# FFN causal convolution in a decoder block: from matmuls with diagonal matrices to multiply-adds on the vector engine

## The chip, the cores and the metric

The kernel runs on the 8 NeuronCores of one Trainium2 chip. Each core works alone on 4 of the 32 sequences; there is no exchange between cores. The metric is the device time of the slowest core in microseconds (us). Engines are named as the profile names them: PE (TensorE, matmuls), DVE (vector), ACT (scalar, activations), POOL (GpSimd), SP (DMA issue). PSUM is the memory that PE writes, in 8 banks of 128 partitions by 512 float32; SBUF is the working memory.

## What is computed

One hybrid decoder block on x of 32 x 2048 x 1024. The first half (a gated 31-tap convolution beside sliding-window attention, merged by gates) isn't touched. The second half is a gated feed-forward layer with a 3-tap causal convolution over time, for each of 5632 channels by itself:

```python
h = rms_norm(x, ln_ffn_pre[l])
up = causal_depthwise_conv(h @ w_up[l], ffn_dw_w[l], ffn_dw_b[l])   # width 3
f_gate, f_val = jnp.split(up, 2, axis=-1)
z = jax.nn.silu(f_gate) * f_val
x = x + rms_norm(z @ w_down[l], ln_ffn_post[l])
```

So with p = h @ w_up, channel by channel: up[t] = w2 p[t] + w1 p[t-1] + w0 p[t-2] + b.

## The kernel before, in words

**Tiles.** A core's 4 sequences of 2048 are cut in 16 tiles of 512 tokens, four to a sequence. Tiles 0, 4, 8 and 12 are the first of a sequence (`first`). For each tile the phases run in the order A1, B, A2, C, D, E (loop at the end of `build_program`). Activations are held with channels on the 128 partitions and the 512 tokens along the free dimension.

**Order of the work.** Every helper (`MM`, `ACT`, `STT`, `TT`, `TS`, `CP`, `DMA`) appends one operation to the list of its engine; each engine runs its list strictly in that order. `Prog.op` (L50) finds the dependences by key: an operation waits, by semaphore, for the last writer of what it reads, and for the readers of what it writes. Two details matter. DVE, ACT and POOL are "strict": they wait by semaphore for their own earlier operations too, where one depends on the other. And an operation that reads a PSUM bank also waits for the readers of that bank on other engines.

**PSUM.** `next_bank` (L348) hands out banks 0 to 3 in turn. Banks 4 and 7 serve the transposes.

**Phase E (L737), the feed-forward half.** It has 11 units of four chunks; a chunk is 128 of the 5632 channels. Chunks come in pairs, 22 to a tile: which = 0 is the gate, which = 1 the value. For each chunk, before the change:

1. `proj_chunk` (L509): 8 matmuls of 128x128 by 128x512 give p in a bank.
2. ACT copies the bank to `raw` in SBUF as bf16 (a ring of four), POOL puts the last two columns of the tile before in front of it (from `rawhalo`) and saves this tile's last two.
3. `conv_part` of the chunk before: 3 matmuls of diagonal weight matrices (`fdring`, loaded from DRAM by `fload`, 0.96 MB for ten chunks) with `raw` shifted by 0, 1 and 2 columns, into another bank. For the gate ACT takes Silu of it, with the bias, to `sg`. For the value DVE does one scalar_tensor_tensor: (bank + bias) * `sg`, to `zT`.

The convolution of a chunk is held back by one chunk (`pend`), so that PE always has the next projection to do meanwhile.

Between the units stand pieces of the next tile. At u = 4, `pre_stats` (L460) four times: on ACT a Square of 1024 columns and the read of its accumulator, a small DVE and a small POOL operation. At u = 5, 6, 7, 8, `pre_T` (L465) once each: DVE scales 128 tokens to `hTm` (L312), PE transposes them in 8 pieces (L342), and ACT (even) or DVE (odd) copies the result to `hTa`. The last tile has neither.

After the 22 pairs `post_norm` (L683) multiplies `zT` by w_down (4 x 2 groups of 22 matmuls, 176), each of which needs all 22 pieces of `zT`; norm, residual and store follow.

**Setup.** Before the first tile, `build_diags` (L428, L435) makes the diagonal matrices on DVE, 128x128 each: 248 for the long convolution (wF) and 132 for the feed-forward one (wG), stored to DRAM in 8 and 5 DMAs. Behind them the weights are scaled, cast to bf16 and stored, and a fence ends the setup.

Lines of the profile: L334 is any matmul of `MM`, L342 a transpose, L306 any ACT operation without accumulator, L305 one with it, L317 any scalar_tensor_tensor (STT), L321 any tensor_tensor, L312 and L313 any tensor_scalar, L324 a copy, L435 the diagonal matrices.

Of the kernel before, what the change touches and what calls it, by code (L numbers as in the profile page):

```python
# [6 lines left out]
F32 = mybir.dt.float32  # L7
BF16 = mybir.dt.bfloat16
# [171 lines left out]
def build_program():  # L180
# [19 lines left out]
    def sb(name, shape, dt):  # L200
        return nc.alloc_sbuf_tensor(name, shape, dt).ap()
# [7 lines left out]
    kT = [sb("kT0", [128, 640], BF16), sb("kT1", [128, 640], BF16)]  # L209
    V = sb("V", [128, 5, 2, 66], BF16)  # L210
    uhalo = sb("uhalo", [128, 8, 30], BF16)
    rawhalo = sb("rawhalo", [128, 44, 2], BF16)
    prm = sb("prm_sb", [128, NPRM], F32)
    rowp = sb("rowp_sb", [128, NROW], F32)
    esink = sb("esink", [128, 16], F32)
# [11 lines left out]
    def sub(off, n):  # L227
        return arena[:, off:off + n]
# [18 lines left out]
    sig = sub(49392, 2048).bitcast(F32).rearrange("p (s t) -> p s t", s=2)  # L247
    wEs = sub(0, 22528).rearrange("p (h k t) -> p h k t", h=2, k=22)
    zT = sub(22528, 11264).rearrange("p (c t) -> p c t", c=22)
    raw = sub(33792, 2064).rearrange("p (s t) -> p s t", s=4)  # L250
    sg = sub(35856, 2048).bitcast(F32).rearrange("p (s t) -> p s t", s=2)
    fdring = sub(39440, 7680).rearrange("p (s m t) -> p s m t", s=2, m=30)
    stin = sub(0, 8192).bitcast(F32).rearrange("p (s t) -> p s t", s=2)
    stout = sub(8192, 4096).rearrange("p (s t) -> p s t", s=2)
    identf = sub(12288, 1024).bitcast(F32)
# [11 lines left out]
    for sl in range(2):  # L267
        R("usq%d" % sl, 8432 + sl * 512, 8432 + (sl + 1) * 512)
        for kb in range(2):
            for half in range(2):  # L270
                o = 21744 + sl * 2048 + kb * 1024 + half * 512
                R("PT%d_%d_%d" % (sl, kb, half), o, o + 512)
        for g in range(2):
            for b2 in range(2):
                o = 25840 + sl * 1024 + (g * 8 + 4 * b2) * 64
                R("atm%d_%d_%d" % (sl, g, b2), o, o + 256)
        R("tA%d" % sl, 45296 + sl * 1024, 45296 + (sl + 1) * 1024)
        R("tB%d" % sl, 47344 + sl * 1024, 47344 + (sl + 1) * 1024)
        R("sig%d" % sl, 49392 + sl * 1024, 49392 + (sl + 1) * 1024)
        R("rt%d" % sl, 43248 + sl * 1024, 43248 + (sl + 1) * 1024)  # L280
        R("wE%d" % sl, sl * 11264, (sl + 1) * 11264)
        R("sg%d" % sl, 35856 + sl * 1024, 35856 + (sl + 1) * 1024)
        R("fdr%d" % sl, 39440 + sl * 3840, 39440 + (sl + 1) * 3840)
        R("stin%d" % sl, sl * 4096, (sl + 1) * 4096)
        R("stout%d" % sl, 8192 + sl * 2048, 8192 + (sl + 1) * 2048)
    for n in range(4):
        R("aT%d" % n, 27888, 31984)
        R("rawh%d" % n, 33792 + n * 516, 33792 + n * 516 + 2)
        R("raw%d" % n, 33792 + n * 516 + 2, 33792 + (n + 1) * 516)
    R("fx0", 39440, 40464)  # L290
    R("fx1", 40464, 41488)
    R("posi", 40176, 41200)
    R("cosT", 41200, 42224)
    R("sinT", 42224, 43248)
# [4 lines left out]
    def DMA(q, out, in_, reads=(), writes=(), extra=()):  # L299
        return P.op(q, lambda e: e.dma_start(out=out, in_=in_), reads, writes, dma=True, extra=extra)  # L300

    def ACT(out, in_, func, reads, writes, scale=1.0, bias=0.0, accum=None):
        def fn(e):
            if accum is not None:
                return e.activation(out=out, in_=in_, func=func, scale=scale, bias=bias, accum_out=accum)  # L305
            return e.activation(out=out, in_=in_, func=func, scale=scale, bias=bias)  # L306
        return P.op("act", fn, reads, writes)
# [21 lines left out]
    def MM(out, pairs, reads, writes, start=True, stop=True):  # L329
        def fn(e):  # L330
            n = len(pairs)
            ins = None
            for i, (l, r) in enumerate(pairs):
                ins = e.matmul(out, lhsT=l, rhs=r, start=(start and i == 0), stop=(stop and i == n - 1))  # L334
            return ins
        return P.op("pe", fn, reads, writes)
# [11 lines left out]
    def next_bank():  # L348
        b = bank_ctr[0] % 4
        bank_ctr[0] += 1  # L350
        return b
# [19 lines left out]
    def pcol(off, j=0):  # L371
        return prm[:, off + j:off + j + 1]
# [55 lines left out]
    def build_diags(dst, cols):  # L428
        slot = pc[0] % 2
        pc[0] += 1  # L430

        def fn(e):
            ins = None
            for m, col in enumerate(cols):
                ins = e.tensor_scalar(out=stbf[:, slot, m, :], in0=ident, scalar1=prm[:, col:col + 1],  # L435
                                      scalar2=None, op0=ALU.mult)
            return ins
        P.op("dve", fn, ["ident", "prm"], ["stin%d" % slot])
        n = len(cols)
        stores.append(DMA("act", dst[:, 0:n * 128], stbf[:, slot, 0:n, :].rearrange("p m t -> p (m t)"),  # L440
                          ["stin%d" % slot], ()))

    for c in range(8):
        build_diags(wF[c], [O_CW + c * 31 + k for k in range(31)])
    for u in range(5):
        chs = range(10 * u, min(44, 10 * u + 10))
        build_diags(wG[u], [O_FW + ch * 3 + k for ch in chs for k in range(3)])
    prep(win_d, wA, 8, 6528, O_G1)
    prep(wb_d, wB, 8, 2048, None)
    prep(wout_d, wC, 8, 1024, None)  # L450
# [286 lines left out]
    def phase_E(i):  # L737
        first = (i % 4 == 0)
        b = i % 2
        if i + 1 < NT:  # L740
            load_x(i + 1)
        pend = [None]

        def conv_part(rs, ch, which, j2, sgl, fslot):
            bc = next_bank()
            MM(ps[:, bc, :], [(fdring[:, fslot, (ch % 10) * 3 + k, :], raw[:, rs, k:k + 512]) for k in range(3)],
               ["raw%d" % rs, "rawh%d" % rs, "fdr%d" % fslot], ["ps%d" % bc])
            if which == 0:
                ACT(sg[:, sgl, :], ps[:, bc, :], AF.Silu, ["ps%d" % bc, "prm"], ["sg%d" % sgl], bias=pcol(O_FB, ch))
            else:  # L750
                STT(zT[:, j2, :], ps[:, bc, :], pcol(O_FB, ch), sg[:, sgl, :], ALU.add, ALU.mult,
                    ["ps%d" % bc, "sg%d" % sgl, "prm"], ["z%d" % j2])

        def fload(uu):
            nch = min(44, 10 * uu + 10) - 10 * uu
            fs = uu % 2
            DMA("sp", fdring[:, fs, 0:nch * 3, :], wG[uu][:, 0:nch * 3 * 128].rearrange("p (m t) -> p m t", t=128),
                (), ["fdr%d" % fs])
            return fs

        fsl = [fload(0)]
        fnext = [None]
        for u in range(11):
            slot = wload(wD[u])
            if u == 2:
                for hh in range(2):
                    DMA("sp", wEs[:, hh, :, :], wE[hh], (), ["wE%d" % hh])
            if u == 4 and i + 1 < NT:
                for s in range(4):
                    pre_stats((i + 1) % 2, s)  # L770
            if u in (5, 6, 7, 8) and i + 1 < NT:
                pre_T((i + 1) % 2, u - 5, "a")
            for half in range(2):
                j2 = 2 * u + half
                sgl = j2 % 2
                for which in range(2):
                    ch = 2 * j2 + which
                    bk = proj_chunk(slot, 2 * half + which, "b")
                    rs = rctr[0] % 4
                    rctr[0] += 1  # L780
                    ACT(raw[:, rs, 2:514], ps[:, bk, :], AF.Copy, ["ps%d" % bk], ["raw%d" % rs])

                    if ch % 10 == 0 and ch > 0:
                        fsl[0] = fnext[0]
                    if (ch + 4) % 10 == 0 and ch + 4 < 44:
                        fnext[0] = fload((ch + 4) // 10)
                    if first:
                        MEMSET("pool", raw[:, rs, 0:2], 0.0, ["rawh%d" % rs])
                    else:
                        CP("pool", raw[:, rs, 0:2], rawhalo[:, ch, :], ["rh%d" % ch], ["rawh%d" % rs])  # L790
                    CP("pool", rawhalo[:, ch, :], raw[:, rs, 512:514], ["raw%d" % rs], ["rh%d" % ch])
                    if pend[0] is not None:
                        conv_part(*pend[0])
                    pend[0] = (rs, ch, which, j2, sgl, fsl[0])
        conv_part(*pend[0])
        t0 = i * 512
        outs = []

        def store(s):
            outs.append(DMA("act", y_d[t0 + s * 128:t0 + (s + 1) * 128, :], xbuf[:, b, s, :], ["xb%ds%d" % (b, s)], ()))  # L800
        post_norm(i, [(wEs[:, 0, :, :], "wE0"), (wEs[:, 1, :, :], "wE1")], 22, zT,
                  ["z%d" % j for j in range(22)], 1024,
                  [(sg[:, 0, :], "sg0"), (sg[:, 1, :], "sg1"),
                   (sub(39440, 1024).bitcast(F32), "fx0"), (sub(40464, 1024).bitcast(F32), "fx1")],
                  hook_a=store)
        return outs

# [95 lines left out]
```

How the kernel before makes its waits and increments, by code:

```python
            def run(e, eng):  # L125
                for r in self.ops[e]:
                    for e2, i2 in r["waits"].items():
                        eng.wait_ge(csem[e2], self.ops[e2][i2]["cval"])
                    dw = {}
                    for (e2, i2) in r["dma_waits"]:
                        q, s, v = dma_sem_val(e2, i2)
                        dw[(q, s)] = max(dw.get((q, s), 0), v)
                    for (q, s), v in dw.items():
                        eng.wait_ge(dsem[q][s], v)
                    if r["fn"] is None:
                        continue
                    if r["dma"]:
                        j = r["dma_j"]
                        if j >= N:
                            eng.wait_ge(dsem[e][j % N], 16 * (j // N))
                    ins = r["fn"](eng)
                    if r["dma"]:
                        ins.then_inc(dsem[e][r["dma_j"] % N], 16)
                    elif r["signal"]:
                        ins.then_inc(csem[e], 1)
                if e == "sp":
                    dw = {}
                    for (e2, i2) in final_waits:
                        q, s, v = dma_sem_val(e2, i2)
                        dw[(q, s)] = max(dw.get((q, s), 0), v)
                    for (q, s), v in dw.items():
                        eng.wait_ge(dsem[q][s], v)
```

## Time and profile before

| what | value |
|---|---|
| time, median of 2 runs | 7197.71 us (7196.68 to 7198.75) |
| the profiled execution, its own time | 7192.8 us |
| its span (slowest core, core 1) | 7191.3 us; the eight cores 7166.3 to 7191.3 us |
| mean granted TensorE clock | 0.949 of 2.4 GHz on core 1 |
| busy | PE 5924.2 us (82%), ACT 2076.3 (29%), DVE 2047.9 (28%), POOL 759.4 (11%) |
| HBM | 903.60 MB read, 82.97 MB written, 137 GB/s over the span |
| DMAs for the diagonal matrices of phase E | 64 of 960 KB and 16 of 384 KB, landing in 5.8 and 3.9 us |

The profile is of one execution; its span is 1.5 us less than that execution's own time. Durations of matmuls are modelled: one of 512 columns is shown as some 380 ns although they start closer together than that, so spacing is read from groups. "Busy" of an engine is the time in which it has an instruction under way. Where a line of the timeline merges x2 or x8 instructions, its time is from the start of the first to the end of the last.

### The profile page before, as it was taken

How to read it: one execution, taken by the hardware profiler on the slowest of the kernel's cores; microseconds unless marked ns; L12 is line 12 of the kernel's file. 1: busy time of each engine (PE TensorE's matmuls, PEld its weight loads, DVE VectorE, ACT ScalarE, POOL GpSimd, SP SyncE). 2: the span in 40 equal slices, each digit the busy share in tenths (PEclk: the TensorE clock that was granted, in tenths of full speed). 3: DMA queues.
4: the chain of work that ended last, by engine and by line, in shares of the span. 5: the costliest groups of instructions: out<-in, count | busy, mean ns of one | idle time of the engine just before them, and what ended most of it. 6: DMA issues, size and time to landing. Idle time of an engine off the chain costs nothing.

```text
span 7191.3 us, 91301 instructions; the slowest of 8 cores (7166.3 to 7191.3 us)
## 1 busy us (share of the span) xinstructions
PE 5924.2 (82%) x29280; PEld 2699.0 (38%) x29280; DVE 2047.9 (28%) x4677; ACT 2076.3 (29%) x3410; POOL 759.4 (11%) x2025
## 2 busy tenths in 40 slices
PE   0009898989989798998979799897989989898988
PEld 0004343434434343443434344343434434343443
DVE  4113223232323223232232423223232323223232
ACT  0113323233332323333232333323233232323232
POOL 0000101011010101101010101101010110101011
PEclk9999898999989999998989899898989999898999
DMA  6773333333343333334333333333333333333332
GB/s 213 251 253 134 148 114 145 117 120 136 125 156 120 139 125 124 133 116 161 122 130 127 146 115 133 133 133 137 116 145 114 133 133 128 141 120 137 125 110 116
DMA packets 192001, 992.48 MB, mean 138 GB/s; under 512 B 16304, under 2 KB 70192, under 8 KB 121776
## 3 DMA queue, kind: packets, MB, share of 16 engines
q1 hardware_dynamic: 142592, 903.66, 34.9%
q10 hardware_dynamic: 48944, 82.98, 3.1%
q8 instruction: 248, 4.06, 0.2%
q14 instruction: 217, 1.78, 0.1%
HBM read 903.60 MB, written 82.97 MB: 137 GB/s over the span
## 4 chain that ended last, share of the span: by engine, by line
PE 76%; DVE 9%; DMA 6%; ACT 4%; issue 3%; POOL 1%; DVEq 0%; ACTq 0%; POOLq 0%; SPq 0%
PE ps L334 75%; ACT junk L305 2%; DMA wA<-arena 2%; DVE arena L661 2%; ACT arena L306 2%; DMA wD<-arena 2%; PE ps L342 2%; DVE xbuf L317 1%; DVE arena L321 1%; DVE arena L435 1%; DVE ps L603 1%; DMA wE<-arena 1%; POOL st L321 1%; DVE arena L312 1%; DVE arena L317 1%
## 5 line engine op out<-in xcount | busy, mean ns | idle before, releaser
L334 PE MATMUL ps<-hTa,wring 128*128 128x512 bf16 x6400 | 1417.0, 383 | 42.1 <-DVE arena L321 40.2
L334 PE MATMUL ps<-hTb,wring 128*128 128x512 bf16 x5632 | 1382.6, 390 | 17.2 <-DVE hTb L324 17.2
L334 PE MATMUL ps<-arena,wring 128*128 128x512 bf16 x6016 | 1347.9, 384 | 30.2 <-DVE arena L324 15.5
L306 ACT ACTIVATE arena<-ps 128x512 bf16<-128x512 f32 (+1 forms) x1392 | 813.0, 619 | 1529.5 <-PE ps L334 1357.4
L334 PE MATMUL ps<-arena 128*128 128x512 bf16 x4928 | 1191.3, 381 | 65.4 <-POOL arena L324 31.2
L334 PEld LDWEIGHTS ps<-hTa,wring 128*128 128x128 bf16 x6400 | 628.9, 99 | 815.1 <-issue 88.0
L334 PEld LDWEIGHTS ps<-arena,wring 128*128 128x128 bf16 x6016 | 591.5, 99 | 764.7 <-issue 72.6
L342 PE MATMUL ps<-ident,hTm 128*128 128x128 bf16 x1024 | 105.0, 265 | 917.6 <-DVE hTm L312 917.1
L334 PEld LDWEIGHTS ps<-hTb,wring 128*128 128x128 bf16 x5632 | 559.3, 100 | 716.7 <-issue 102.3
L334 PEld LDWEIGHTS ps<-arena 128*128 128x128 bf16 x4928 | 480.0, 98 | 660.8 <-issue 92.5
L317 DVE SCALAR_TENSOR_TENSOR arena<-ps,prm_sb,arena 128x512 bf16<-128x512 f32 x352 | 264.3, 751 | 1360.0 <-ACT arena L306 952.1
L321 POOL TENSOR_TENSOR arena<-arena 128x512 bf16<-128x512 f32 x256 | 324.6, 1268 | 2545.3 <-DVE arena L321 1307.9
L306 ACT ACTIVATE arena<-ps,prm_sb 128x512 f32<-128x512 f32 (+1 forms) x608 | 403.7, 685 | 637.2 <-PE ps L334 616.7
L305 ACT ACTIVATE junk<-ps 128x512 bf16<-128x512 f32 x256 | 152.9, 597 | 1284.4 <-PE ps L334 1271.5
L317 DVE SCALAR_TENSOR_TENSOR arena<-arena,ps 128x512 f32<-128x512 bf16 (+1 forms) x384 | 264.2, 688 | 643.1 <-PE ps L334 326.3
L342 PEld LDWEIGHTS ps<-ident,hTm 128*128 128x128 bf16 x1024 | 84.5, 119 | 958.3 <-issue 943.9
L321 DVE TENSOR_TENSOR arena<-ps,rowp_sb 128x512 f32<-128x512 f32 x256 | 177.1, 692 | 722.4 <-ACT junk L305 721.8
L321 POOL TENSOR_TENSOR st<-st,mhalf 128x1 f32<-128x1 f32 x256 | 158.9, 621 | 1865.2 <-DVE st L313 1865.2
L306 ACT ACTIVATE arena<-arena,prm_sb 128x512 bf16<-128x512 f32 (+3 forms) x172 | 158.9, 924 | 673.3 <-DVE arena L321 253.3
L334 PE MATMUL ps<-wring,arena 128*128 128x512 bf16 x1024 | 303.7, 466 | 42.4 <-POOL arena L321 42.4
L324 POOL COPY rawhalo<-arena 128x2 bf16<-128x2 bf16 x704 | 129.7, 184 | 1559.9 <-ACT arena L306 1555.3
L306 ACT ACTIVATE arena<-ps,hb 128x512 bf16<-128x512 f32 x256 | 176.0, 687 | 267.3 <-PE ps L334 267.3
(66 smaller groups left out, 3023.6 us busy)
## 6 DMA issues: line engine op xcount, KB each, us to landing
wring<-wA SPq DMA_DIRECT2D x192, 1024.0 KB, 4.9
wring<-wD SPq DMA_DIRECT2D x176, 1024.0 KB, 7.1
wring<-wF SPq DMA_DIRECT2D x128, 992.0 KB, 5.6
arena<-wE SPq DMA_DIRECT2D x32, 2816.0 KB, 15.1
wring<-wB SPq DMA_DIRECT2D x64, 1024.0 KB, 4.8
arena<-wG SPq DMA_DIRECT2D x64, 960.0 KB, 5.8
xbuf<-x SPq DMA_DIRECT2D x16, 2048.0 KB, 9.4
wring<-wC SPq DMA_DIRECT2D x32, 1024.0 KB, 4.9
```

What stands on the lines that cost most here:

```text
L305: return e.activation(out=out, in_=in_, func=func, scale=scale, bias=bias, accum_out=accum)
L306: return e.activation(out=out, in_=in_, func=func, scale=scale, bias=bias)
L312: return e.tensor_scalar(out=out, in0=in0, scalar1=s1, scalar2=None, op0=op0)
L317: return P.op("dve", lambda e: e.scalar_tensor_tensor(out=out, in0=in0, scalar=scalar, in1=in1, op0=op0, op1=op1), reads, writes)
L321: return P.op(eng, lambda e: e.tensor_tensor(out=out, in0=in0, in1=in1, op=op), reads, writes)
L324: return P.op(eng, lambda e: e.tensor_copy(out=out, in_=in_), reads, writes)
L334: ins = e.matmul(out, lhsT=l, rhs=r, start=(start and i == 0), stop=(stop and i == n - 1))
L342: ins = e.transpose(out=o, in_=i_, identity=ident)
L435: ins = e.tensor_scalar(out=stbf[:, slot, m, :], in0=ident, scalar1=prm[:, col:col + 1], scalar2=None, op0=ALU.mult)
L603: P.op("dve", lambda e: e.reciprocal(out=ps[:, 5, :], in_=var), ["tB0"], ["ps5"])
L661: ins = e.tensor_scalar(out=attn_tm[:, asl, h * 64:(h + 1) * 64], in0=o3[:, cc, 0:64], scalar1=st[:, 16 + 4 * bank2 + cc:17 + 4 * bank2 + cc],
```

## The change

The three matmuls, the bf16 copy with its halo, the ring of diagonal matrices and their building in the setup go. ACT writes w2 * p + b straight from the bank to a float32 accumulator (a ring of four, `accb`), and copies the bank's last two columns to `fhalo` (float32, double-buffered over the tiles). DVE adds w1 * p and w0 * p, shifted by one and two columns, in place, both from the bank. In tiles that are not the first of a sequence DVE adds the halo in two more operations on 2 and 1 columns. The gate's Silu then reads the accumulator, the value's product is a tensor_tensor.

```diff
-    rawhalo = sb("rawhalo", [128, 44, 2], BF16)
+    fhalo = sb("fhalo", [128, 2, 44, 2], F32)
...
-    for u in range(5):
-        chs = range(10 * u, min(44, 10 * u + 10))
-        build_diags(wG[u], [O_FW + ch * 3 + k for ch in chs for k in range(3)])
...
-        def conv_part(rs, ch, which, j2, sgl, fslot):
-            bc = next_bank()
-            MM(ps[:, bc, :], [(fdring[:, fslot, (ch % 10) * 3 + k, :], raw[:, rs, k:k + 512]) for k in range(3)],
-               ["raw%d" % rs, "rawh%d" % rs, "fdr%d" % fslot], ["ps%d" % bc])
...
-                    rs = rctr[0] % 4
+                    k = rctr[0] % 4
                     rctr[0] += 1
-                    ACT(raw[:, rs, 2:514], ps[:, bk, :], AF.Copy, ["ps%d" % bk], ["raw%d" % rs])
...
+                    a_ = accb[:, k, :]
+                    ak = "acc%d" % k
+                    pk = "ps%d" % bk
+                    w0, w1, w2 = (pcol(O_FW, ch * 3 + t) for t in range(3))
+                    ACT(a_, ps[:, bk, :], AF.Identity, [pk, "prm"], [ak], scale=w2, bias=pcol(O_FB, ch))
+                    ACT(fhalo[:, par, ch, :], ps[:, bk, 510:512], AF.Copy, [pk], ["fh%d_%d" % (par, ch)])
+                    STT(a_[:, 1:512], ps[:, bk, 0:511], w1, a_[:, 1:512], ALU.mult, ALU.add, [pk, ak, "prm"], [ak])
+                    STT(a_[:, 2:512], ps[:, bk, 0:510], w0, a_[:, 2:512], ALU.mult, ALU.add, [pk, ak, "prm"], [ak])
+                    if not first:
+                        hk = "fh%d_%d" % (1 - par, ch)
+                        STT(a_[:, 0:2], fhalo[:, 1 - par, ch, 0:2], w0, a_[:, 0:2], ALU.mult, ALU.add, [hk, ak, "prm"], [ak])
+                        STT(a_[:, 0:1], fhalo[:, 1 - par, ch, 1:2], w1, a_[:, 0:1], ALU.mult, ALU.add, [hk, ak, "prm"], [ak])
+                    if which == 0:
+                        ACT(sg[:, sgl, :], a_, AF.Silu, [ak], ["sg%d" % sgl])
                     else:
-                        CP("pool", raw[:, rs, 0:2], rawhalo[:, ch, :], ["rh%d" % ch], ["rawh%d" % rs])
-                    CP("pool", rawhalo[:, ch, :], raw[:, rs, 512:514], ["raw%d" % rs], ["rh%d" % ch])
-                    if pend[0] is not None:
-                        conv_part(*pend[0])
-                    pend[0] = (rs, ch, which, j2, sgl, fsl[0])
-        conv_part(*pend[0])
+                        TT("dve", zT[:, j2, :], a_, sg[:, sgl, :], ALU.mult, [ak, "sg%d" % sgl], ["z%d" % j2])
```

The buffers `sg` and `fx` of phase E move in the arena; nothing else changes.

## Rows read from the trace of the kernel before

**Rows 1.** The page, chain that ended last, shares by engine
```profile
PE 76%; DVE 9%; DMA 6%; ACT 4%; issue 3%; POOL 1%; DVEq 0%; ACTq 0%; POOLq 0%; SPq 0%
```

**Rows 2.** Stretches: length, PE, PEld, DVE, ACT, POOL busy, clock, DMA, GB/s
```profile
2055.66:2170.66 115.00, 110.92 (x516) 49.74 (x517) 21.11 (x32) 48.67 (x77) 15.51 (x91) 0.96 0.39 145
7036.09:7144.96 108.87, 107.39 (x484) 47.66 (x485) 16.52 (x22) 41.96 (x67) 13.32 (x87) 0.98 0.32 123
2025.00:2033.00 8.00, 6.65 (x24) 2.85 (x24) 0.88 (x3) 2.40 (x5) 0.52 (x1) 0.65 0.01 3
```

**Rows 3.** Timeline of PE in one phase E, DVE's last (start, length, idle)
```profile
2055.66 6.38 PE L334 MATMUL ps<-hTb,wring 128*128 128x512 bf16 x16 [1.16 <-DVE hTb L324]
...
2098.15 1.89 PE L334 MATMUL ps<-hTb,wring 128*128 128x512 bf16 x8
2102.82 1.44 PE L334 MATMUL ps<-arena 128*128 128x512 bf16 x3 [2.79 <-POOL arena L324]
...
2109.61 0.61 PE L342 MATMUL ps<-ident,hTm 128*128 128x128 bf16 x8
...
2169.66 0.75 DVE L317 SCALAR_TENSOR_TENSOR arena<-ps,prm_sb,arena 128x512 bf16<-128x512 f32 x1 [2.62 <-PE ps L334]
...
2170.66 38.15 PE L334 MATMUL ps<-arena 128*128 128x512 bf16 x176 [1.11 <-DVE arena L317]
```

**Rows 4.** Groups of instructions, shapes kept apart (busy us, mean ns)
```profile
L317 DVE SCALAR_TENSOR_TENSOR arena<-ps,prm_sb,arena 128x512 bf16<-128x512 f32 x352 | 264.3, 751 | 1360.0 <-ACT arena L306 952.1 <-PE ps L334 407.9
...
L306 ACT ACTIVATE arena<-ps,prm_sb 128x512 f32<-128x512 f32 x352 | 241.9, 687 | 47.9 <-PE ps L334 27.4 <-ACT arena L306 7.5
...
L306 ACT ACTIVATE arena<-arena,prm_sb 128x512 bf16<-128x512 f32 x128 | 104.1, 813 | 253.5 <-DVE arena L321 253.3
...
L305 ACT ACTIVATION_READ_ACCUMULATOR junk<-ps 128x1 f32 x256 | 49.7, 194 | 0.0
...
L306 ACT ACTIVATE arena<-arena 128x512 f32<-128x512 f32 x48 | 30.2, 629 | 84.3 <-DVE arena L313 70.5 <-DVE arena L312 13.7
```

**Rows 5.** Timeline around the layer norm (DVE, ACT): hand-overs and pairs
```profile
2296.17 0.69 DVE L312 TENSOR_SCALAR arena<-ps 128x512 f32<-128x512 f32 x1 [47.69 <-PE ps L334]
...
2296.96 0.63 ACT L306 ACTIVATE arena<-arena 128x512 f32<-128x512 f32 x1 [0.83 <-DVE arena L312]
2297.69 0.69 DVE L317 SCALAR_TENSOR_TENSOR arena<-ps,arena 128x512 f32<-128x512 f32 x1 [0.83 <-ACT arena L306]
...
2305.09 1.28 DVE L321 TENSOR_TENSOR arena<-ps,arena 128x512 f32<-128x512 f32 x2
...
2306.29 1.47 DVE L321 TENSOR_TENSOR arena<-arena,ps 128x512 f32<-128x512 bf16 x2
```

**Rows 6.** Timeline of phase D's norm and first transpose (DVE, PE)
```profile
2013.62 0.15 DVE L321 TENSOR_TENSOR st<-st 128x1 f32<-128x1 f32 x1
2013.87 0.15 DVE L313 TENSOR_SCALAR st<-st 128x1 f32<-128x1 f32 x1
...
2014.83 1.62 DVE L317 SCALAR_TENSOR_TENSOR xbuf<-arena,st,xbuf 128x512 f32<-128x512 f32 x2 [0.81 <-POOL st L321]
...
2024.37 0.74 DVE L312 TENSOR_SCALAR hTm<-xbuf,st 128x1024 bf16<-128x1024 f32 x1
...
2025.26 1.01 PE L342 MATMUL ps<-ident,hTm 128*128 128x128 bf16 x8 [9.89 <-DVE hTm L312]
...
2026.06 2.34 PE L334 MATMUL ps<-wring,arena 128*128 128x512 bf16 x5
```

**Rows 7.** Timeline of ACT in phase E at u = 4
```profile
2096.14 0.69 ACT L306 ACTIVATE arena<-ps,prm_sb 128x512 f32<-128x512 f32 x1 [0.16 <-ACT arena L306]
2096.73 1.05 ACT L305 ACTIVATE junk<-xbuf 128x1024 bf16<-128x1024 f32 x1
...
2101.50 1.06 ACT L306 ACTIVATE arena<-ps 128x512 bf16<-128x512 f32 x2
```

**Rows 8.** Timeline of DVE in the setup
```profile
10.62 61.84 DVE L435 TENSOR_SCALAR arena<-ident,prm_sb 128x128 bf16<-128x128 bf16 x380
```

More of the change, by code:

```diff
@@ L249, in build_program @@
     zT = sub(22528, 11264).rearrange("p (c t) -> p c t", c=22)
-    raw = sub(33792, 2064).rearrange("p (s t) -> p s t", s=4)
-    sg = sub(35856, 2048).bitcast(F32).rearrange("p (s t) -> p s t", s=2)
-    fdring = sub(39440, 7680).rearrange("p (s m t) -> p s m t", s=2, m=30)
+    accb = sub(33792, 4096).bitcast(F32).rearrange("p (s t) -> p s t", s=4)
+    sg = sub(37888, 2048).bitcast(F32).rearrange("p (s t) -> p s t", s=2)
+    fxb = sub(39936, 2048).bitcast(F32).rearrange("p (s t) -> p s t", s=2)
     stin = sub(0, 8192).bitcast(F32).rearrange("p (s t) -> p s t", s=2)
@@ L281, in build_program @@
         R("wE%d" % sl, sl * 11264, (sl + 1) * 11264)
-        R("sg%d" % sl, 35856 + sl * 1024, 35856 + (sl + 1) * 1024)
-        R("fdr%d" % sl, 39440 + sl * 3840, 39440 + (sl + 1) * 3840)
+        R("sg%d" % sl, 37888 + sl * 1024, 37888 + (sl + 1) * 1024)
+        R("fx%d" % sl, 39936 + sl * 1024, 39936 + (sl + 1) * 1024)
         R("stin%d" % sl, sl * 4096, (sl + 1) * 4096)
@@ L287, in build_program @@
         R("aT%d" % n, 27888, 31984)
[L288 to L291, printed above, removed]
+        R("acc%d" % n, 33792 + n * 1024, 33792 + (n + 1) * 1024)
     R("posi", 40176, 41200)
@@ L741, in phase_E @@
             load_x(i + 1)
-        pend = [None]
-        def conv_part(rs, ch, which, j2, sgl, fslot):
-            bc = next_bank()
-            MM(ps[:, bc, :], [(fdring[:, fslot, (ch % 10) * 3 + k, :], raw[:, rs, k:k + 512]) for k in range(3)],
-               ["raw%d" % rs, "rawh%d" % rs, "fdr%d" % fslot], ["ps%d" % bc])
[L748 to L762, printed above, removed]
+        par = i % 2
         for u in range(11):
@@ L778, in phase_E @@
                     bk = proj_chunk(slot, 2 * half + which, "b")
-                    rs = rctr[0] % 4
+                    k = rctr[0] % 4
                     rctr[0] += 1
-                    ACT(raw[:, rs, 2:514], ps[:, bk, :], AF.Copy, ["ps%d" % bk], ["raw%d" % rs])
[L783 to L788, printed above, removed]
-                    else:
-                        CP("pool", raw[:, rs, 0:2], rawhalo[:, ch, :], ["rh%d" % ch], ["rawh%d" % rs])
-                    CP("pool", rawhalo[:, ch, :], raw[:, rs, 512:514], ["raw%d" % rs], ["rh%d" % ch])
-                    if pend[0] is not None:
-                        conv_part(*pend[0])
-                    pend[0] = (rs, ch, which, j2, sgl, fsl[0])
-        conv_part(*pend[0])
+                    a_ = accb[:, k, :]
[12 more added lines that the diff above has]
+                        ACT(sg[:, sgl, :], a_, AF.Silu, [ak], ["sg%d" % sgl])
+                    else:
+                        TT("dve", zT[:, j2, :], a_, sg[:, sgl, :], ALU.mult, [ak, "sg%d" % sgl], ["z%d" % j2])
         t0 = i * 512
@@ L803, in phase_E @@
                   [(sg[:, 0, :], "sg0"), (sg[:, 1, :], "sg1"),
-                   (sub(39440, 1024).bitcast(F32), "fx0"), (sub(40464, 1024).bitcast(F32), "fx1")],
+                   (fxb[:, 0, :], "fx0"), (fxb[:, 1, :], "fx1")],
                   hook_a=store)
```

## The prediction

> **What bounds the kernel now.** I read three views in this order. The chain that ended last lies on PE for 76% of the span, on DVE for 9%, on ACT for 4% [rows 1]: PE's work sets the end. The busy times by stretch then show what phase E, the only phase that changes, looks like. In one of a middle tile PE is busy for 110.9 of 115.0 us at a granted clock of 0.96; ACT is busy for 48.7 us of it, DVE for 21.1 [rows 2]. In the last tile, which has no work for a next one, E takes 108.9 us [rows 2]. So a pair of chunks costs some 4.75 us of PE, 22 matmuls at 0.216 us (38.15 us for 176 [rows 3]), and the other two engines have slack. At last the timeline of PE in E: one bubble of 2.79 us at u = 4, where ACT is busy with the next tile's squares, and none before the transposes of u = 5 [rows 3]. On time removed from PE alone E would gain much; the question is what ACT and DVE then do in their lists' order.
>
> **The change, part by part.**
>
> *PE loses* 3 of 11 matmuls a chunk. A pair needs 16 x 0.216 = 3.45 us. That gives 1.3 us a pair only if the others keep up.
>
> *The order on ACT and DVE.* ACT's list reads for each pair: Identity of the gate chunk, its halo copy, Silu, then Identity of the value chunk, halo copy, then the next pair. Silu waits for all of the gate chunk's DVE work, and the next Identity stands behind it. DVE can start the value chunk only when that Identity and halo copy are done. So the two engines take turns, and nothing lies beside: while DVE does the gate chunk, ACT stands at Silu; while ACT does Silu, Identity and copy, DVE has nothing. Only during the value chunk does ACT prepare the next gate chunk. Before, the convolution on PE stood between and neither waited long.
>
> *Durations.* A big STT (bank, pointer scalar, float32 from SBUF) is the form removed here, 751 ns [rows 4]. The four of a chunk depend each on the one before; two dependent STTs of 755 ns take 1.62 us together, so one follows the other after 0.86 us [rows 6]. The 2- and 1-column STTs have no row. The nearest, 1-column operations in a dependent pair, start 0.25 us apart and last 0.15 [rows 6]; below that they can hardly come. From above I take 0.38, as each also reads a pointer scalar and a second tensor. I take 0.29 apart and 0.19 long, nearest to the row. Identity with two pointers from a bank has no row: with one it is 687 ns, and on SBUF two pointers take 813 against 629 with none [rows 4], so 0.09 each: 0.78 us (0.69 to 0.87). Silu from SBUF without pointers I take as 0.63 [rows 4]. The halo copy I take as the accumulator read, 0.194 [rows 4], so 0.20. Hand-overs DVE to ACT and ACT to DVE are 0.10 [rows 5]. Independent neighbours overlap: on ACT the next starts 0.10 before the end of a bank read of 0.69 [rows 7], 0.14 before that of one of 0.60 (two in 1.06 [rows 7]); on DVE two of 0.69 take 1.28, so 0.10 too [rows 5].
>
> *The turn of a pair, tile not first of its sequence.* Gate chunk on DVE: 0.86 + 0.86 + 0.29 + 0.19 = 2.20. Hand-over 0.10. Silu to Identity 0.49. Identity to copy 0.67. Copy 0.20. Hand-over 0.10. Value chunk on DVE: 0.86 + 0.86 + 0.29 + 0.29 = 2.30. Product to the next STT 0.60. Sum 6.66 us, against 4.75 before and 3.45 of PE work. In the first tiles the small STTs fall away: 1.61 + 1.56 + 1.72 + 0.60 = 5.49 us. Bounds: by the small STTs and Identity, 6.4 to 7.1 and 5.4 to 5.6.
>
> *A page's rule that would change this.* The dependent pair of tensor_tensors takes 1.47 us, the independent one of the same length 1.28 [rows 5]; a dependence on DVE costs some 0.2 us. The Trainium skill, "VectorE: DVE Perf Modes", section "The DRAIN you can't avoid", says that a semaphore between two DVE operations costs nothing extra. The trace disagrees here; by the rule the sum would be 0.4 ms less (third rival).
>
> *Start and end of E.* E starts after an idle PE: the first 16 matmuls take 6.38 us [rows 3], near twice the 3.45 of full clock. The first chunk takes 3.8, then Identity and copy with the hand-over 0.97: DVE begins 4.8 us after PE. The last pair ends with the whole product and the hand-over to PE (0.25, from the end of the last STT to the first of the 176 matmuls [rows 3]): 7.00, or 5.83 in first tiles. Bare E: 4.8 + 21 x 6.66 + 7.0 = 151.7 us; first tiles 4.8 + 115.3 + 5.8 = 125.9.
>
> *The squares at u = 4* keep ACT for 4.77 us (2096.73 to 2101.50 [rows 7]), then Identity and copy 0.97. Beside that lies the value chunk of DVE, 3.0. Stall 2.7 us.
>
> *The transposes at u = 5 to 8* are a new wait, on PE. PE runs up to four chunks ahead, then meets the transposes, which wait for `hTm`; DVE gets to that only after the last product of the unit before. The next projection stands behind the transposes on PE, ACT's Identity waits for the projection and DVE for that. So nothing is left in hand: hTm 0.75, hand-over 0.15 [rows 6], 8 transposes, a projection, 0.97. PE will have been idle for some 10 us by then. After 9.89 us of idle the transposes take 1.01 against 0.61 (0.80 to the next start), and five matmuls 2.34 us, so 0.43 each when the last one's modelled length of 0.63 is taken off, the 1.2 GHz level, at a mean granted clock of 0.65 over the 8 us [rows 3, 6, 2]. The projection is 8 x 0.43, with its drain 3.8. Sum 6.5 us, four times 26.0; at full clock 4.3 and 17. Before, this cost only the transposes.
>
> *Per tile.* 151.7 + 2.7 + 26.0 = 180.4 against 115.0: +65.4, in 11 tiles +719. First tiles: 154.6 against 115: +39.5, in 4 tiles +158. Last tile 151.7 against 108.9: +43. Sum +920.
>
> *Behind E* the 176 matmuls now start after an idle of over 10 us, some nine of them at half clock, each 0.21 later: +2 us, 16 times +32.
>
> *Setup.* 380 matrices take 61.84 us one after another [rows 8], 0.163 each; 132 go: -21 us, before the first weight load. I count it whole since DVE alone works then.
>
> *At nothing:* POOL's copies, 80 DMAs on SP's queue and the `fload` waits go. PE's matmuls hid them, and what is late next is the turn above, which they don't touch. The halo reads wait for a copy of a tile before, long done.
>
> *Sum:* 920 + 32 - 21 = +931 us. On the profiled execution's own 7192.8 that is 8124; the median of the runs stands 5 us above it, so 8128 us.
>
> **The rivals.**
>
> *Half clock all through E* (chance 0.15). PE now works in bursts of 1.7 us with idles of 1.2 and 2.1. For it: 2.79 us of idle cost the clock in rows 3, three matmuls in 1.44 us. Against: after 1.11 us of idle the 176 run at full clock. At 1.2 GHz a pair needs 16 x 0.427 = 6.83 us of PE and PE bounds it: +0.17 x 22 x 12 + 1.34 x 22 x 4 = +163, 8291 us. "TensorE: Matmul & The Clock Gate", in the Trainium skill, section "A second HAM failure mode: psum-queue depth-cycling", describes such a case: short idles while PE cycles through banks let the clock swing.
>
> *DVE-bound without turns* (0.07). If ACT had the value's Identity done while DVE works on the gate, DVE would run through: 2 x 2.30 + 0.60 = 5.20 us a pair, first tiles 4.04. Less 1.46 x 352 = 513: 7615 us. Against it stands ACT's list, Silu before the next Identity.
>
> *Dependences cost nothing on DVE* (0.03): seven steps of 0.19 a pair less, three in first tiles: -351 - 50, 7727 us. Against: rows 5 and 6.
>
> *Faster* (0.01). The place is DVE's and ACT's pair in E: if both together stayed under PE's 3.45 us, PE would bound E and gain 1.3 x 352 = 461, some 6730 us. It decides from the pair's period: with the other stalls, E is shorter than before only below (115.0 - 28.7 - 5.1) / 22 = 3.69 us. Four STTs of 751 ns and a product alone are 3.7, so the rows speak against it. That the change doesn't do what it says is excluded: no convolution matmul is left in E.
>
> **How the numbers follow.** Forecast 0.72, rivals 0.15, 0.07, 0.03 and 0.01, and 0.02 for a loss of another size. The range goes from 7930 (transposes at full clock -130, small terms at their low ends -60) to 8320 (small STTs at 0.38 add 95, or the half clock's 8291); the two middle rivals and some of the tails are left out. A measurement of this kernel tells about 2% from no change. Slower by over 2%: 0.98, within 2%: 0.01, faster: 0.01.
>
> **What would show it.** In the changed profile E should take 180 us in middle tiles, 155 in first ones, 152 in the last; STTs of 751 ns that follow at 0.86; DVE before the value's first STT idle for some 1.5 us, released by ACT; ACT idle for about 4.3 us at Silu, released by DVE; PE idle 10 us before four transposes a tile. It is wrong if L334 still leads the chain in E (half clock), if DVE has no gaps (second rival), or if PE isn't idle before the transposes. DVE's share of the chain should rise from 9% to over 30%.

## The result, and the profile after

| | before | after |
|---|---|---|
| executions with both dies at the same clock | 7188 to 7199 us | 8194.5 to 8206.3 us |
| ratio, 95% interval | | 1.1403 [1.1385, 1.1421] |
| median of all executions beside each other | 7306.75 us (10) | 8346.35 us (11) |
| profiled execution's span, granted clock | 7191.3 us, 0.949 | 8193.0 us, 0.894 |

The change makes the kernel 14% slower. The median of all executions holds some in which the cores of a die ran at a lower clock, which the comparisons below leave out, and it lies above the stated range, which went to 8320 us; the executions of the first row lie in the range, some 75 us above the predicted 8128.

The page's part 4 of the kernel after, the chain that ended last by engine:

```profile
PE 52%; DVE 23%; issue 9%; ACT 8%; DMA 5%; DVEq 1%; POOL 1%; ACTq 0%; POOLq 0%; SPq 0%
```

Against [rows 1] PE falls from 76 to 52% and DVE rises from 9 to 23%, less than the 30% that the prediction named as a sign. The busy times of two phases E, a middle tile and the first of a sequence (columns as in [rows 2]):

```profile
2230.86:2415.17 184.31, 96.79 (x384) 38.83 (x385) 103.51 (x208) 54.35 (x121) 2.13 (x4) 0.81 0.24 87
...
4637.22:4793.39 156.17, 94.17 (x385) 38.67 (x386) 84.17 (x120) 54.45 (x121) 2.16 (x4) 0.83 0.28 104
```

The middle tile took 115.0 us before [rows 2]. Now it takes 184.3, and no engine is busy for even 60% of it: DVE 103.5, PE 96.8, ACT 54.4. Everything is slower and nobody is busy: here the engines wait for each other, as the timelines below show. Over the 16 tiles, E took 1836 us before and 2811 after, +974 of the +1002 us of span.

The timeline of DVE and ACT of the kernel after, start, length, idle before:

```profile
2385.55 0.75 DVE L314 SCALAR_TENSOR_TENSOR arena<-ps,prm_sb,arena 128x510 f32<-128x510 f32 x1
2386.40 0.54 DVE L314 SCALAR_TENSOR_TENSOR arena<-fhalo,prm_sb,arena 128x2 f32<-128x2 f32 x2
...
2387.05 0.69 DVE L318 TENSOR_TENSOR arena<-arena 128x512 bf16<-128x512 f32 x1
2387.66 1.59 DVE L314 SCALAR_TENSOR_TENSOR arena<-ps,prm_sb,arena 128x511 f32<-128x511 f32 x2
...
2389.35 0.54 DVE L314 SCALAR_TENSOR_TENSOR arena<-fhalo,prm_sb,arena 128x2 f32<-128x2 f32 x2
...
2389.99 0.63 ACT L303 ACTIVATE arena<-arena 128x512 f32<-128x512 f32 x1 [4.74 <-DVE arena L314]
2390.53 0.76 ACT L303 ACTIVATE arena<-ps,prm_sb 128x512 f32<-128x512 f32 x1
2391.19 0.16 ACT L303 ACTIVATE fhalo<-ps 128x2 f32<-128x2 f32 x1
2391.24 0.78 ACT L303 ACTIVATE arena<-ps,prm_sb 128x512 f32<-128x512 f32 x1
2391.52 1.60 DVE L314 SCALAR_TENSOR_TENSOR arena<-ps,prm_sb,arena 128x511 f32<-128x511 f32 x2 [1.62 <-PE ps L331]
```

The first three rows are the end of a value chunk and its product. Read on from 2387.66. DVE works on the gate chunk until 2389.89. At 2389.99 ACT starts Silu, after 4.74 us of idle, released by DVE. Identity follows 0.54 later, the halo copy 0.66 after it. At 2391.52 DVE starts the value chunk after 1.62 us of idle. (The row names PE, but the bank's matmuls had long ended; what ended last is the halo copy at 2391.35.) From gate to gate it is 6.82 us, 2387.66 to 2394.48.

The first pair of a phase E is longer. The same view at the start of the phase that begins at 2230.86:

```profile
2235.54 1.60 DVE L314 SCALAR_TENSOR_TENSOR arena<-ps,prm_sb,arena 128x511 f32<-128x511 f32 x2 [4.93 <-ACT fhalo L303]
...
2237.87 1.28 ACT L303 ACT_TABLE_LOAD   x1 [2.50 <-DVE arena L314]
2239.16 0.63 ACT L303 ACTIVATE arena<-arena 128x512 f32<-128x512 f32 x1
...
2243.59 1.60 DVE L314 SCALAR_TENSOR_TENSOR arena<-ps,prm_sb,arena 128x511 f32<-128x511 f32 x2
```

ACT loads a table for 1.28 us in front of the first Silu, and the pair takes 8.05 us (2235.54 to 2243.59). The kernel before has the same load once in each phase E, but there PE went on beside it without a gap. In the same tile of the kernel before:

```profile
2062.82 1.28 ACT L306 ACT_TABLE_LOAD   x1
```

Now it lies in the turn, in all 16 tiles.

The timeline of PE of the kernel after, around the transposes of u = 5 and 6 and at the end of E:

```profile
2290.16 1.89 PE L331 MATMUL ps<-hTb,wring 128*128 128x512 bf16 x8 [1.88 <-DVE arena L314]
2308.33 1.01 PE L339 MATMUL ps<-ident,hTm 128*128 128x128 bf16 x8 [16.28 <-DVE hTm L309]
2309.13 8.29 PE L331 MATMUL ps<-hTb,wring 128*128 128x512 bf16 x32
2328.26 1.01 PE L339 MATMUL ps<-ident,hTm 128*128 128x128 bf16 x8 [10.84 <-DVE hTm L309]
...
2415.17 5.28 PE L331 MATMUL ps<-arena 128*128 128x512 bf16 x12 [13.19 <-DVE arena L318]
```

PE stands 16.28 and 10.84 us in front of transposes that cost nothing but themselves before [rows 3], then does four projections at once and stands again. From one set of transposes to the next it is 19.93 us, for two pairs of 6.82: 6.3 us of stall each. Before the 176 matmuls of the next stage it waits 13.19 us.

The groups of the new operations, shapes kept apart:

```profile
L314 DVE SCALAR_TENSOR_TENSOR arena<-ps,prm_sb,arena 128x511 f32<-128x511 f32 x704 | 526.1, 747 | 947.6 <-ACT fhalo L303 859.1 <-PE ps L331 88.5
...
L314 DVE SCALAR_TENSOR_TENSOR arena<-fhalo,prm_sb,arena 128x2 f32<-128x2 f32 x528 | 116.4, 220 | 56.4 <-DVE arena L314 1.8
...
L303 ACT ACTIVATE arena<-ps,prm_sb 128x512 f32<-128x512 f32 x704 | 529.2, 769 | 394.1 <-PE ps L331 394.0
...
L303 ACT ACTIVATE arena<-arena 128x512 f32<-128x512 f32 x400 | 251.8, 629 | 1414.2 <-DVE arena L314 1330.2 <-DVE arena L310 70.3 <-DVE arena L309 13.4
...
L303 ACT ACTIVATE fhalo<-ps 128x2 f32<-128x2 f32 x704 | 117.3, 167 | 0.0
```

The first STT of a chunk alone stands behind 948 us of DVE idle, and Silu behind 1330 of the 1414 us of ACT idle, those that end with DVE's L314 (the other 48 operations of the row belong to the layer norm): the two sides of one wait. The removed product's form took 751 ns [rows 4], the new STTs take 747.

### The profile page after: what moved, and what is told of

Read it like the earlier page. It is cut to its first block, busy times and chain, and to the rows that moved or that the text cites. A ratio compares the mean times of both kernels' runs of the same rounds, so it can differ in the third digit from the quotient of the medians.

```text
span 8193.0 us, 86908 instructions; the slowest of 8 cores (8183.8 to 8193.0 us)
## 1 busy us (share of the span) xinstructions
PE 5739.0 (70%) x27168; PEld 2534.0 (31%) x27168; DVE 3259.4 (40%) x7009; ACT 2180.2 (27%) x4114; POOL 553.9 (7%) x617
## 4 chain that ended last, share of the span: by engine, by line
PE 52%; DVE 23%; issue 9%; ACT 8%; DMA 5%; DVEq 1%; POOL 1%; ACTq 0%; POOLq 0%; SPq 0%
PE ps L331 50%; DVE arena L314 15%; ACT arena L303 6%; ACT junk L302 2%; PE ps L339 2%; DMA wA<-arena 2%; DVE arena L655 2%; DMA wD<-arena 1%; DVE xbuf L314 1%; DVE arena L318 1%; DVE hTm L309 1%; DVEq L128 1%; DVE ps L597 1%; DMA wE<-arena 1%; POOL st L318 1%
## 5 line engine op out<-in xcount | busy, mean ns | idle before, releaser
L331 PE MATMUL ps<-hTb,wring 128*128 128x512 bf16 x5632 | 1497.6, 424 | 424.8 <-DVE arena L314 404.1
L314 DVE SCALAR_TENSOR_TENSOR arena<-ps,prm_sb,arena 128x511 f32<-128x511 f32 (+1 forms) x1408 | 1052.8, 748 | 1024.7 <-ACT fhalo L303 859.1
L339 PE MATMUL ps<-ident,hTm 128*128 128x128 bf16 x1024 | 129.2, 307 | 1570.2 <-DVE hTm L309 1569.7
L303 ACT ACTIVATE arena<-ps,prm_sb 128x512 f32<-128x512 f32 (+1 forms) x960 | 691.0, 746 | 989.0 <-PE ps L331 988.9
L331 PE MATMUL ps<-arena 128*128 128x512 bf16 x2816 | 651.0, 396 | 191.4 <-DVE arena L318 191.4
L303 ACT ACTIVATE arena<-arena 128x512 f32<-128x512 f32 (+2 forms) x419 | 275.3, 657 | 1532.4 <-DVE arena L314 1330.2
L303 ACT ACTIVATE arena<-ps 128x512 bf16<-128x512 f32 (+1 forms) x688 | 394.4, 642 | 518.4 <-PE ps L331 345.1
L314 DVE SCALAR_TENSOR_TENSOR arena<-arena,ps 128x512 f32<-128x512 bf16 (+1 forms) x384 | 264.1, 688 | 644.2 <-PE ps L331 325.9
L331 PEld LDWEIGHTS ps<-arena 128*128 128x128 bf16 x2816 | 284.1, 101 | 561.1 <-issue 256.0
L303 ACT ACTIVATE arena<-arena,prm_sb 128x512 bf16<-128x512 f32 (+1 forms) x172 | 170.0, 989 | 645.2 <-DVE arena L318 251.2
```

Source lines behind the costliest of these rows:

```text
L314: return P.op("dve", lambda e: e.scalar_tensor_tensor(out=out, in0=in0, scalar=scalar, in1=in1, op0=op0, op1=op1), reads, writes)
L339: ins = e.transpose(out=o, in_=i_, identity=ident)
```

## The experiments

The theory: in E, ACT and DVE take turns because Silu stands in ACT's list in front of the value chunk's Identity (6.82 us a pair), and on top PE meets the transposes with nothing in hand. Rivals: DVE's amount of work; PE at half clock.

### Silu later

```diff
                     ACT(fhalo[:, par, ch, :], ps[:, bk, 510:512], AF.Copy, [pk], ["fh%d_%d" % (par, ch)])
+                    if which == 1:
+                        ACT(sg[:, sgl, :], gate[0], AF.Silu, [gate[1]], ["sg%d" % sgl])
...
                     if which == 0:
-                        ACT(sg[:, sgl, :], a_, AF.Silu, [ak], ["sg%d" % sgl])
+                        gate = (a_, ak)
```

> One edit to the changed kernel: ACT's Silu of the gate chunk is issued after the value chunk's Identity and halo copy instead of before them. Theory (ACT and DVE take turns because Silu stands in front of the next Identity): the turn breaks and DVE runs through; a pair takes 1.70 + 0.65 for each chunk and 0.61 for the product, 5.3 us against 6.82 in the changed kernel, in first tiles 4.0 against 5.55. That is 1.5 us x 352 = 535 us less, some 7660 us. Rival 'DVE is the bound by its amount of work': no change, 8195. Rival 'PE at half clock bounds the pair': no change either, 8195.

Measured 7644.5 and 7656.8 us, ratio to the kernel before 1.0637 [1.0606, 1.0668]; 7660 was expected. Its timeline of DVE and ACT, one pair:

```profile
2149.65 1.60 DVE L314 SCALAR_TENSOR_TENSOR arena<-ps,prm_sb,arena 128x511 f32<-128x511 f32 x2
2151.35 0.55 DVE L314 SCALAR_TENSOR_TENSOR arena<-fhalo,prm_sb,arena 128x2 f32<-128x2 f32 x2
...
2151.85 1.60 DVE L314 SCALAR_TENSOR_TENSOR arena<-ps,prm_sb,arena 128x511 f32<-128x511 f32 x2
2151.99 0.63 ACT L303 ACTIVATE arena<-arena 128x512 f32<-128x512 f32 x1 [3.07 <-DVE arena L314]
...
2154.21 0.69 DVE L318 TENSOR_TENSOR arena<-arena 128x512 bf16<-128x512 f32 x1
2154.82 1.60 DVE L314 SCALAR_TENSOR_TENSOR arena<-ps,prm_sb,arena 128x511 f32<-128x511 f32 x2
```

Within the pair DVE has no idle left: the value chunk starts at 2151.85 while ACT does Silu beside it, and the pair takes 5.17 us. One ACT instruction, moved behind two others, is worth 550 us. Both rivals expected no change and fall. DVE's amount is now the bound, and at 5.17 it is still over the 4.75 of PE before.

### Scaling earlier

The scaling of the next tile's tokens (`TS` to `hTm`) is taken out of `pre_T` and issued one pair earlier:

```diff
+                if half == 1 and u in (4, 5, 6, 7) and i + 1 < NT:
+                    pre_scale((i + 1) % 2, u - 4)
```

> One edit to the changed kernel: the scaling of the next tile's tokens to hTm on DVE (four a tile) is issued one pair of chunks earlier; transposes and copies stay. Theory (PE meets the transposes with nothing in hand, and scaling, transposes and one projection then lie on the path): the stall of 6.3 us at each of the four units goes, 6.3 x 4 x 15 = 378 us less, some 7815 us. Rival 'the units are longer by the copies to hTa and the scaling on DVE alone': only the order changes, at most 1 us a unit, 8135 to 8195 us.

Measured 7857.8 us (one execution), 340 less than the changed kernel against 378 expected; a middle phase E takes 163.3 us instead of 184.4. So the stall is the place of one DVE instruction in its list, not the copies or its length. It doesn't go wholly, since PE still waits for the scaling, one pair less long (PE's timeline in this kernel):

```profile
2232.65 1.01 PE L339 MATMUL ps<-ident,hTm 128*128 128x128 bf16 x8 [9.52 <-DVE hTm L309]
2233.46 8.32 PE L331 MATMUL ps<-hTb,wring 128*128 128x512 bf16 x31
2247.34 1.01 PE L339 MATMUL ps<-ident,hTm 128*128 128x128 bf16 x8 [5.55 <-DVE hTm L309]
```

### Both

> Both edits together, late Silu and early scaling. Theory: the two losses lie behind each other on one path and add, 535 + 378: some 7280 us, still above the kernel before. Rival 'PE bounds phase E once the waits are gone': E would be 16 x 0.216 x 22 = 76 us and the kernel well under 7000.

Measured 7332.9 us (one execution); some 7280 was expected. The two losses add: 862 us back of 1002, where the two edits alone gave 550 and 337. A middle E takes 128.5 us, a first one 101.8, less than the 115 of the kernel before, since DVE has no halo operations there. In the last tile, 120.5 against 108.9 us, 22 pairs at some 5.2 instead of 4.75 us make up 10 of the 11.6 more: DVE's amount of work. In a middle tile waits remain besides: the pair at the squares takes 8.6 us, the eight at the transposes 5.5 to 6.2. PE is busy for 88 of 129 us and doesn't bound, so that rival falls.

### Without the halo operations

This kernel leaves out the two operations of 2 and 1 columns in every tile, so the first two columns of each tile lack the tile before.

> The changed kernel without the two halo operations of 2 and 1 columns on DVE, in all tiles (the first two columns of each tile lack the taps of the tile before). Theory (a serial turn, each step counts whole): 0.31 us for each of the four a pair, 1.25 us x 22 x 12 tiles = 330 us less, 7865 us; all tiles then look like first ones (E 156 us). Rival 'DVE has slack in the pair': under 50 us less.

Measured 7859.8 and 7938.0 us; 7865 was expected. The profile is of the second execution; on its core 4, with a span of 7862.3 us, middle tiles take 156.6 us in E, as first ones do. The four operations of a pair do six columns of work between them and cost 27.8 us a tile, 1.26 a pair, four times the 0.31 us at which they follow each other.

### Three matmuls back on PE

```diff
+        if which == "b":
+            MM(ps[:, b, :], [(wring[:, slot, kc, j * 128:(j + 1) * 128], hT[:, kc, :]) for kc in range(3)],
+               ["wr%d" % slot] + HTB, ["ps%d" % b])
```

> The changed kernel with three more matmuls for each chunk (the first three of the projection are done once beforehand into the same bank and overwritten), so PE has 11 a chunk again as before the change. Theory (PE is off the path in a pair): 22 x 0.216 = 4.75 us lie under the 6.82 of the turn and cost nothing; they show only where a projection is waited for alone: 3 x 0.43 at four transposes and one start a tile, some 100 us more, 8295. Rival 'PE at half clock bounds the pair': 22 x 0.43 = 9.4 us a pair, 900 us more, over 9000.

Measured 8259.5 and 8260.7 us: 38% more matmuls in E cost 60 us against 100 expected, under 1% (ratio to before 1.1461 [1.1376, 1.1547]; beside the changed kernel's 1.1403 it can't be told from no change by the interval, but the profiled middle phases E are 189.2 against 184.4 us). In pairs PE is off the path: their period stays at 6.83 us. The half-clock rival expected over 9000 and falls. As the edit also changes what PE does (the granted clock in a middle E is 0.83 here, 0.81 in the changed kernel), the changed kernel's own rows are the plainer evidence: PE is busy for 96.8 of 184.3 us in E, and groups of eight take 1.89 us and wait for DVE in between.

### Gate on PE, value on DVE

If what counts is each engine's period in its list's order, the work can be split: PE keeps the gate's convolution, so Silu depends on PE and not on DVE, and DVE does one chunk of two.

```diff
-                    if pend[0] is not None:
-                        conv_part(*pend[0])
...
+                ACT(a_, ps[:, bv, :], AF.Identity, [pk, "prm"], [ak], scale=w2, bias=pcol(O_FB, ch))
+                ACT(fhalo[:, par, j2, :], ps[:, bv, 510:512], AF.Copy, [pk], ["fh%d_%d" % (par, j2)])
+                gate_conv(rs, j2, sgl, fsl[0])
...
+                TT("dve", zT[:, j2, :], a_, sg[:, sgl, :], ALU.mult, [ak, "sg%d" % sgl], ["z%d" % j2])
```

> A split of the convolution: the gate chunk's stays three diagonal matmuls on PE as in the kernel before, the value chunk's is done on ACT and DVE as in the changed kernel, and the next tile's scaling to hTm is issued one pair earlier. Theory (what counts is the period of a pair on each engine in its list's order): PE has 19 matmuls, 4.10 us a pair against 4.75 in the kernel before; DVE has one chunk and the product, 2.35 + 0.61, about 3.0; ACT some 2.2, and Silu of the gate waits for PE, not for DVE. PE bounds it: 0.65 x 352 = 229 us less than the kernel before, 11 less for 66 diagonal matrices, some 60 more at the end of each phase E, where the last value chunk is waited for (about 4 us x 16): some 7020 us. Rival 'ACT and DVE take turns here too': a period over 4.75, no gain, 7190 or more.

Measured 7046.0 us (one execution), beside 7192.6, 7194.9 and 7233.1 of the kernel before; 7020 was expected. It was run again:

> The same kernel as the split with early scaling, for a profile without disturbance and an interval. Theory: one undisturbed execution took 7046 us against 7193 to 7195 of the kernel before on the same chip, so 2.0% faster (ratio 0.979 to 0.981), a pair at 4.10 us with PE led by itself, and an idle of PE only at the squares (u = 4) and behind the last pair. Rival 'ACT and DVE take turns here too': a period over 4.75 and a ratio of 1.00 or more.

Measured 7043.4, 7043.8 and 7107.9 us, beside 7190.3 and 7199.7. With the first run's, the median is 7044.9 us of four against 7194.9 of five, a ratio of 0.979, and the mean 7060.3 against 7202.1, 0.980. So the split is about 2% faster than the kernel before, without an interval of its own, and the gain is some 25 us smaller than forecast. The timeline of PE in the second run, on core 2 with a span of 7030.6 us:

```profile
2022.62 3.61 PE L338 MATMUL ps<-hTb,wring 128*128 128x512 bf16 x16
2026.07 0.81 PE L338 MATMUL ps<-arena 128*128 128x512 bf16 x3
...
2054.28 0.84 PE L338 MATMUL ps<-arena 128*128 128x512 bf16 x3 [3.43 <-ACT fhalo L310]
...
2069.81 0.61 PE L346 MATMUL ps<-ident,hTm 128*128 128x128 bf16 x8 [0.28 <-DVE hTm L316]
...
2117.04 39.48 PE L338 MATMUL ps<-arena 128*128 128x512 bf16 x176 [3.96 <-DVE arena L325]
```

A pair takes 4.10 us (2026.07 to the 2030.17 of the next), PE stands once at the squares, hardly at the transposes, and 3.96 us for the last value chunk. E is 105.5 us against 115.0 [rows 2].

### The split with the scaling in its old place

> The split of the convolution as in the run before, but the scaling to hTm stays where it was, at the start of units 5 to 8. Theory (PE meets the transposes with nothing in hand): behind the last projection of a unit lie ACT 1.0, DVE 3.0, the scaling 0.9, against 0.65 of convolution on PE: 4 to 5 us of idle, and matmuls at half clock after it, 5 to 6.5 x 60 = 300 to 390 us more than with early scaling. Rival 'DVE has slack, so its place doesn't matter': the same time within 30 us.

Measured 7434.8 us (one execution), 390 more than with early scaling, at the upper end of the 300 to 390. The timeline of PE, two of the four transposes:

```profile
2167.51 1.01 PE L346 MATMUL ps<-ident,hTm 128*128 128x128 bf16 x8 [4.38 <-DVE hTm L316]
2168.32 4.89 PE L338 MATMUL ps<-hTb,wring 128*128 128x512 bf16 x16
...
2173.69 3.61 PE L338 MATMUL ps<-hTb,wring 128*128 128x512 bf16 x16
...
2182.26 1.01 PE L346 MATMUL ps<-ident,hTm 128*128 128x128 bf16 x8 [4.31 <-DVE hTm L316]
```

An idle of only 4.4 us on PE, yet E grows from 105.4 to 130.9 us, 6.4 for each of four: the rest is the half clock after the idle (1.01 us for eight transposes against 0.61, and 4.89 us for the next 16 matmuls against the 3.61 of the 16 after them). In this kernel all of DVE has slack, and still one instruction in the wrong place turns a gain of 2% into a loss of 3.3%.

## Where the prediction was right, and which terms were wrong

Forecast +931 us on the profiled execution, measured +1002 (8194.5 against 7192.8). The mechanism was right; two steps of the sum failed.

- **"The median of the runs stands 5 us above it".** The forecast is made for the median of all executions, and this step takes it from the profiled one by an offset seen on two executions of the kernel before. Measured, the median is 8346.35 us, 152 above the profiled 8194.5. Of the 218 us by which it exceeds 8128, 147 lie here, and this carries it 26 us over the range's upper end; the executions compared here lie inside.
- **The size of the loss in E, 920 us.** Measured are 974. The turn of a pair was sized at 6.66 us and takes 6.82, in 12 tiles 42 us. The table load in front of the first Silu (1.28 us) was in no term, so it was put at nothing: 16 of them are 20 us. The transposes, sized a little too high, took some 12 back.

The rest of the 71 us is small: behind E 41 us for 32, before the first E -16 for -21, between the tiles +3 for nothing. By the steps of the prediction:

- **The turn.** Right in kind: Silu in front of Identity, both idles, their releasers. Its size was too small: 6.66 us a pair was said, 6.82 measured (first tiles 5.49 said, 5.53 measured in most pairs). The small STTs follow after 0.31 to 0.32 and not 0.29 (220 ns and not 190; the 0.38 kept as upper bound was too high, the nearest row without pointers too low), and from the halo copy's end to DVE it is 0.17, not 0.10, while the copy itself is shorter (0.16). Identity with two pointers was said 0.78 and took 0.77.
- **ACT idle at Silu**, 4.3 said, 4.74 seen; **DVE idle** 1.5 said, 1.62 seen.
- **The squares** and **the transposes.** 6.5 us was said for each of the four stalls, 6.3 measured, and moving one instruction showed the cause. Together with the turn, a middle E was said to take 180.4 us and took 184.3, a first 154.6 and took 156.3, the last 151.7 and took 156.9. In the last, the turn accounts for 3.5 of the 5.2 missing and the table load for 1.3.
- **Behind E**, 2 us a tile were said: the 176 matmuls took 41.1 us in the first tile and 39.4 in the last, against 38.15 [rows 3], 2.5 a tile over all 16.
- **Setup.** 21 us were to go; the first projection of the first tile starts at 531.1 instead of 545.1 us, 14 less. Of that pair of cores, though, the one of before is the latest of its eight: the start lies between 524.8 and 545.1 us over its cores, between 523.6 and 531.1 after. The means are 533.9 and 527.2, so some 7 us went. The step that counts the 21 whole is not borne out; where the rest went was not followed.
- **Half clock as a rival** (0.15): it was there in part, the granted clock in E fell from 0.96 to 0.81, but for the pair it cost nothing: with three more matmuls for each chunk the period stayed, and the rows below show a pair with slow matmuls that is no longer. **DVE-bound without turns** (0.07) was off by its condition alone: with Silu moved it is what happens, 5.17 us a pair against 5.20 said. **Dependences cost nothing:** the rows after again say no, dependent STTs follow at 0.85 us (1.60 for two of 0.75), while the product, on which the next STT doesn't depend, is followed after 0.61. The Trainium skill, "VectorE: DVE Perf Modes", section "The DRAIN you can't avoid", reports that a semaphore after each of eight tensor_copies cost nothing extra. Taken over to the operations here, that differs from the trace by some 0.2 us a step, and the measurement decides.

## What to carry to other kernels

Before work moves off the bounding engine, write down the lists of the engines that take it over and look for an instruction that waits for the other one in front of one that the other waits for; neither engine's own list shows it alone: DVE's takes 5.2 us a pair, the order of both made it 6.8. Moving such an instruction by two places, or the little piece of another stage by one pair, was worth 550 and 340 us, and a split that left both engines under the old period made a gain of some 150 us. What an engine does once a phase, as ACT's table load, is free beside a busy PE and counts whole in a serial turn: it belongs in the sum. A piece of work that PE meets "for free" is free only as long as the engine that feeds it isn't behind.

## What the runs showed that I had not expected

In the phases E of the profiled core of the kernel after, 25 groups of eight matmuls begin after an idle of 1.98 to 2.4 us, and all of them took 2.3 to 3.6 us; 46 begin after 1.8 to 1.9 us, and all took 1.89. That the two go together is shown, which is the cause of which is not. One of the slow groups and the pair around it:

```profile
2243.59 1.60 DVE L314 SCALAR_TENSOR_TENSOR arena<-ps,prm_sb,arena 128x511 f32<-128x511 f32 x2
...
2249.20 2.69 PE L331 MATMUL ps<-hTb,wring 128*128 128x512 bf16 x8 [1.99 <-DVE arena L314]
...
2250.41 1.60 DVE L314 SCALAR_TENSOR_TENSOR arena<-ps,prm_sb,arena 128x511 f32<-128x511 f32 x2
```

The pair takes 6.82 us all the same (2243.59 to 2250.41). The Trainium skill, "TensorE: Matmul & The Clock Gate", section "A second HAM failure mode: psum-queue depth-cycling", describes a clock that swings through short idles while PE cycles through banks, and a throughput that suffers by it; the trace agrees that it swings (0.81 in E), and shows that in these pairs it cost no time.
